# Split MLP activations moved by 64 bytes, and three small moves in the schedule of a two-block layer kernel

**Profile.** The page is one execution under the profiler, slowest core; times in us unless marked ns, Lnnn a source line. Parts: engine busy times, 40 slices in busy tenths (PEclk is TensorE's granted clock), DMA queues, the critical chain, the costliest instruction groups (busy, mean ns, idle before and its releaser), DMA issues.

```text
span 1949.4 us, 34517 instructions
## 1 busy us (share of the span) xinstructions
PE 1921.0 (99%) x15122; PEld 1847.1 (95%) x15122; DVE 1163.1 (60%) x1372; ACT 962.9 (49%) x1211; POOL 0.2 (0%) x4
## 2 busy tenths in 40 slices
PE   8999999999999999999999999999999999999997
PEld 8999999999999999999999999899988889998886
DVE  6777866765766766455656555675544445554554
ACT  6777655553444544444444445555444445444442
POOL 0000000000000000000000000000000000000000
PEclk9999999999999999999999999999999999999999
DMA  8566565666555566666666666466656566665563
GB/s 267 175 193 195 164 210 161 188 185 189 160 155 152 185 199 193 195 194 194 195 195 195 194 195 194 144 210 182 192 187 194 192 194 195 188 199 190 191 193 130
DMA packets 191606, 365.62 MB, mean 188 GB/s; under 512 B 11320, under 2 KB 17760, under 8 KB 191328
## 3 DMA queue, kind: packets, MB, share of 16 engines
q1 hardware_dynamic: 189728, 360.59, 60.2%
q10 hardware_dynamic: 1728, 2.83, 0.5%
HBM read 361.27 MB, written 2.11 MB: 186 GB/s over the span
## 4 chain that ended last, share of the span: by engine, by line
PE 92%; DVE 3%; ACT 2%; issue 1%; DMA 1%; SPq 0%; DVEq 0%; ACTq 0%
PE acc L1840 88%; PE misc L1840 4%; DVE w_lo L1251 1%; ACT w_hi L797 1%; DMA stage<-in_a_in 1%; DVE x L1409 0%; DVE hs L1378 0%; DVE tmp L1405 0%; SPq L750 0%; ACT u_hi L805 0%; PE misc L2128 0%; ACT t_buf L899 0%; ACT i_buf L885 0%; ACT r_buf L885 0%; PE misc L2105 0%
## 5 line engine op out<-in xcount | busy, mean ns | idle before, releaser
L1251 DVE TENSOR_TENSOR w_lo<-stage,w_hi 128x1024 fp32r<-128x1024 f32 (+1 forms) x681 | 828.6, 1221 | 702.0 <-ACT w_hi L797 701.3
L797 ACT ACTIVATE w_hi<-stage 128x1024 fp32r<-128x1024 f32 (+1 forms) x681 | 715.7, 1057 | 798.7 <-PE acc L1840 770.6
L1840 PE MATMUL acc<-u_hi,w_hi 128*128 128x256 f32 x3056 | 851.6, 279 | 11.9 <-DVE w_lo L1251 6.7
L1840 PE MATMUL acc<-u_lo,w_hi 128*128 128x256 f32 x3056 | 846.6, 277 | 0.0
L1840 PE MATMUL acc<-u_hi,w_lo 128*128 128x256 f32 x3056 | 846.4, 277 | 0.0
L1840 PEld LDWEIGHTS acc<-u_hi,w_hi 128*128 128x128 f32 x3056 | 575.2, 188 | 17.9 <-issue 9.0
L1840 PEld LDWEIGHTS acc<-u_hi,w_lo 128*128 128x128 f32 x3056 | 575.0, 188 | 0.0
L1840 PEld LDWEIGHTS acc<-u_lo,w_hi 128*128 128x128 f32 x3056 | 574.9, 188 | 0.1
L1840 PE MATMUL acc<-w_hi,hid_lo 128*128 128x512 f32 x512 | 201.7, 394 | 0.0
L1840 PE MATMUL acc<-w_lo,hid_hi 128*128 128x512 f32 x512 | 200.7, 392 | 0.0
L1840 PE MATMUL acc<-w_hi,hid_hi 128*128 128x512 f32 x512 | 198.7, 388 | 0.0
(11 more groups left out here) (229 smaller groups left out, 2085.6 us busy)
## 6 DMA issues: line engine op xcount, KB each, us to landing
stage<-in_w_up SPq DMA_DIRECT2D x128, 512.0 KB, 3.8
stage<-in_w_down SPq DMA_DIRECT2D x128, 512.0 KB, 4.3
stage<-in_w_in SPq DMA_DIRECT2D x104, 512.0 KB, 3.7
stage<-in_w_gate SPq DMA_DIRECT2D x96, 512.0 KB, 3.9
stage<-in_a_in SPq DMA_DIRECT2D x63, 512.0 KB, 4.2
stage<-in_w_branch SPq DMA_DIRECT2D x48, 512.0 KB, 4.6
stage<-in_a_out SPq DMA_DIRECT2D x32, 512.0 KB, 4.3
stage<-in_ple_gate SPq DMA_DIRECT2D x32, 512.0 KB, 4.4
```

What stands on the lines that cost most here:

```text
L797: e.activation(w_hi[:, buf, a:b], stage[:, slot, a:b], ACT.Copy).then_inc(w_hi_made.up(n, h), 1)
L1251: e.tensor_tensor(w_lo[:, buf, a:b], stage[:, slot, a:b], as32(w_hi[:, buf, a:b]), ALU.subtract).then_inc(w_lo_made.up(n, h), 1)
L1840: return e.matmul(o_, lhs, rhs, start=start, stop=stop, skip_group_check=True)
```

**Starting point.**

| what | value |
|---|---|
| median of 3 runs | 1947.49 us (1947.06 to 1953.46) |
| profiled execution | 1951.27 us, its span 1949.4 us |
| TensorE busy | 1921.0 us (99%) |
| VectorE, ScalarE busy | 1163.1 us (60%), 962.9 us (49%) |
| chain that ended last | TensorE 92% |
| granted TensorE clock | 0.994 in the mean |
| DMA | 365.62 MB, 188 GB/s |

**Task.**

```python
branches = jnp.stack([y_pool, y_conv, y_attn], axis=2)
up = jnp.einsum('bsnc,ncd->bsnd', branches, w_branch[l])
gates = jax.nn.sigmoid((h @ w_gate[l]).reshape(B, S, N_BRANCHES, D) + b_gate[l])
mixed = jnp.sum(gates * up, axis=2) @ w_out[l]
x = x + rmsnorm(mixed, g[1])
h = rmsnorm(x, g[2])
m = jnp.square(jax.nn.relu(h @ w_up[l])) @ w_down[l]     # 2048 -> 8192 -> 2048
x = x + rmsnorm(m, g[3])
```

**Modification.**

`hid_base` is the first multiple of 128 at or behind the end of the fixed buffers, and the regions begin 64 bytes behind it; hid_hi begins at hid_base and hid_lo 64 bytes into region_c. All other pairs keep their places in the regions. The sigmoids of the first mix gate come four steps later, the squares of the last norm on ScalarE come behind its residual steps, and the load of the bias is parted from the store ahead of it and comes two steps later.

```diff
@@ make_plan
     p.at(len(p.tiles) - 3, "bias_rev")
+    p.at(len(p.tiles) - 1, "bias_load")
@@ follow
     elif name == "mixgate":
-        p.at(step + 1, "sigmoids", *args[1:])
+        p.at(step + (5 if args[1:] == (0, 0) else 1), "sigmoids", *args[1:])
...
         for j in range(KT // 2):
             p.at(step + max(2 * j - 1, 0), "residual3", j)
-            p.at(step + min(2 * j + 8, j + 11), "square3", j)
+            p.at(step + KT - 2 + 5 * j // 8, "square3", j)
@@ build
-        region_a = cursor[0]
+        hid_base = (cursor[0] + P - 1) // P * P
+        region_a = hid_base + 64
         region_b = region_a + SPLIT_ACT
         region_c = region_b + SPLIT_ACT
...
-        hid_hi, hid_lo = pair("hid", MLP // 2 // P, region_a, region_c)
+        hid_hi, hid_lo = pair("hid", MLP // 2 // P, hid_base, region_c + 64)
...
-        gain3_row = at("gain3_row", [P, D], F32, region_c + MLP // 2 // P * T * 4)
+        gain3_row = at("gain3_row", [P, D], F32, region_c + 64 + MLP // 2 // P * T * 4)
@@ scalar_program
                 e.wait_ge(rev_copied, 1)
                 e.dma_start(rev_dram, rev[:, :]).then_inc(rev_stored, 16)
+
+            def bias_load():
                 e.wait_ge(rev_stored, 16)
                 e.dma_start(bias[:, :, :], hankel).then_inc(bias_loaded, 16)
```

More of the change, by code:

```diff
@@ L1203, in scalar_program @@
                         bias_rev()
+                    elif name == "bias_load":
+                        bias_load()
                     elif name == "spread":
```

**Predicted.** The prediction took TensorE to bound the kernel, by the step between matmuls. From 1947.5 us it took 4.4 us for hid's alignment and 1.9 us for schedule gaps, giving 1941.2 us; 8 times in 10 between 1930 and 1949.

**Effect.** The edit cost 2.3% of the run time.

The change makes the kernel slower: 1996.02 us in the median of 8 runs (1994.92 to 1996.75) against 1949.95 us (1947.06 to 1954.49), a ratio of 1.0234 with a 95% interval from 1.0222 to 1.0245. The prediction was 1941 us, in a range from 1930 to 1949.

A forecast was written before the change was run, and what follows sets the result against it.

The forecast's parts named there:

- TensorE bounds the kernel; what counts is the step from one matmul to the next.: Whole kernel: TensorE busy outside short gaps; a matmul every 228 ns in the down projection, 113 ns in gates and branches.
- Every other split activation stays 64 past a multiple of 128: Split activations other than hid: they stay 64 bytes past a multiple of 128, the streamed weights on one; no time term.
- 64 bytes can be worth 5.7 ns to a matmul: Alignment price from xc matmuls at 119.6 ns against u1 at 113.9; 8.8 us over the 1536 down matmuls.
- I take half of that, 4.4 us: Down matmuls: aligning hid, the loaded operand, gains 4.4 us, half of 8.8, since which operand the rows price was open.
- The rival that I named: Down matmuls: slow with both operands on multiples of 128, adding 8.8 us, 1954.4 us in all; slower by over 0.3%: 0.15.
- The moves in the schedule give back 1.9 us.: TensorE gaps: 0.7 us from the bias load, 1.2 us from the last norm's squares, nothing priced for the sigmoids.
- The slower side: Whole kernel slower by over 0.3%: chance 0.15; its strongest way, both operands on multiples of 128, gave 1954.4 us.

**Why the prediction was wrong.**

The main cause: the change shifts the three regions of split activations by 128 bytes, and with that the distance, modulo 256, between nearly every streamed activation and the split weights that are loaded against it, from 64 below to 64 above. Some 10,600 matmuls of 256 columns then run at a slow pace of 117.8 ns in place of a fast one of 113.3: 47 us by the start times in the two traces. With that shift alone the kernel took 1976.6 to 2000.5 us against 1949.7. With the weights shifted by 128 modulo 256 in place of the activations it took 1999.3 us; with all buffers shifted together 1948.9, and with the regions shifted by 256 bytes 1950.6. With the change's regions put back and all else of it kept, it took 1962.0 us: 34 of the 46 us lost came back.

Point by point:

- "TensorE bounds the kernel; what counts is the step from one matmul to the next." Right: TensorE was busy for 1969 us in place of 1921, and no other engine's busy time grew by more than 1.4 us.
- "Every other split activation stays 64 past a multiple of 128", and so costs nothing: this is the step that failed. The sum gave these activations no term. The sentence is true of nearly all of them, and the conclusion was wrong: they cost the 47 us. I read the addresses modulo 128 because the change is described so, and did not work out that hid_base + 64 lies 128 bytes above the old start.
- "64 bytes can be worth 5.7 ns to a matmul", from the 119.6 ns of the xc matmuls (the gates of the first recurrence), whose activations lie on a multiple of 128, against the 113.9 of the u1 matmuls behind them, 64 past one. The pair did not price that. In the changed kernel the two still lie so, and they are 1.0 ns apart, 118.8 (5.70 us by 48) and 117.8 (45.23 us by 384):

```profile
78.56 5.70 PE misc L1846 x48
84.26 45.23 PE acc L1846 x384
```

That 5.7 came near the 4.4 ns between the two paces is luck. The trace of before held a warning: the gate matmuls of the gated embedding took 117.5 ns (80 us by 681) with h at the very addresses at which u1 had run at 113.9:

```profile
320.00:400.00 80.00, 80.00 (x681) 80.00 (x680) 60.13 (x73) 45.35 (x60) 0.00 (x0) 1.00 0.62 192
```

With the moves in the schedule alone the same matmuls took 113.3 ns by the start times. A pace that differs at equal addresses has more than one cause, and the price of an address can't be read from one pair of rows.

- "I take half of that, 4.4 us" as hid's gain. The sign was wrong: in the changed kernel the down matmuls went from 228.9 to 231.1 ns, 3.4 us. With hid on a multiple of 128 and the regions unmoved they went to 233.3 ns, 6.8 us, and the second up half behind them took the slow pace too, 6.8 us more. The rival that I named, both operands on a multiple of 128, had the direction for the down matmuls, but its 8.8 us were too much; it had neither the regions nor the half behind. Which of hid's two parts sets the price was not separated.
- "The moves in the schedule give back 1.9 us." Right: alone they close gaps of 0.7 and 1.3 us.
- The slower side had a chance of 0.15 and 1954.4 us as its time; it came to 1996.0.

What stays open: why a distance of 64 above is slow and 64 below is fast. That the reads of the streamed and of the loaded operand get into each other's way is argued from the shape of the thing, and no run here shows it directly. What tips a stretch of matmuls with its activations 64 below into the slow pace is open too; it makes runs of one kernel differ by 20 us (1948.9 and 1967.9 us with all buffers shifted).

The Trainium skill, page "SBUF — State Buffer", section "Who interferes with whom", gives the moving operand and LDWEIGHTS independent read ports and says that "PE and ACT never wait on anyone". By that the place of one operand against the other should make no difference. Here it does: with the split weights alone moved, the step went from 113.0 to 117.4 ns (885 and 852 matmuls in 100 us) at the same clock. Whether a wait at the ports is behind it no run shows.

**What to carry to other kernels.**

Where TensorE runs back to back and every matmul loads new weights, the distance between the streamed and the loaded buffer is a parameter of the kernel: work out the start addresses of both after any change of the layout, modulo 256 and not only by the alignment that the change speaks of. Measure a change of layout and a change of schedule apart, since a 2 us gain disappears behind a 46 us loss. Read the pace of long stretches by counting matmuls in them: TensorE is 99% busy at either pace.

**What the runs showed of the hardware.**

- The stream of fp32r matmuls, each behind its own weight load, has few steady paces at a granted clock of 1.00. With 256 columns they are 113.3 and 117.8 ns, and in this kernel activations 64 below the weights modulo 256 mostly give the fast one, 64 above mostly the slow one; the xc matmuls took 119.6 ns at the same place as the weights and 118.6 in the mean at a distance of 128. With 512 columns the paces are 228.9 ns with hid 64 below and 233.3 with it 64 above, the same 4.4 ns apart; in the changed kernel, with one part of hid at the same place as the weights and the other 128 from it, 231.1.
- A stream can keep its pace through thousands of matmuls (4,900 from 658 us on with all buffers shifted) and through changes of operands (with hid aligned and the regions unmoved, the second up half stayed slow behind the down projection). The changes of pace that were followed came behind other matmuls, a wait, or operands at another distance.
- The same kernel can so have times 20 us apart: 1948.9 and 1967.9 us with all buffers shifted, with one stretch from 658 to 1240 us at 117.8 ns in the longer one.
- All these paces lie above the formula for the gap of an isolated matmul at full clock in the Trainium skill, page "TensorE: Matmul & The Clock Gate", section "Back-to-back issue gap", which gives an estimate of 109 ns for 256 columns and 216 for 512.
